# Tokens read turned from memory, and a norm's factors moved into the weights and behind the products

## The edit

The host hands over the tokens a second time, turned: each tile as 128 channels by 8 blocks by tokens. TensorE's turns of the tokens go, and so does VectorE's scaling of them; the raw tokens are still loaded, for the sums of squares alone. The norm's weights, one per channel, multiply the weights in both steps of their split, which therefore runs in pieces of one block of channels (256 columns, 512 for the gates) with a factor for each partition. The inverse root mean squares act later: on queries, values and gates as a factor in the copies out of PSUM, on keys of branch a in the rope tables, on keys of branch b by a VectorE multiply in PSUM ahead of their split (`scale_b`, three to a unit). For the keys a row of these factors is made by nine turns (`turn_rows`). The slots of the two key weights now hold half of the channels of both branches each, so that both come free behind the last product of keys b. TensorE begins with 34 turns of the identity that nobody reads. The own rows come fourth, the queries of unit 0 stand fourth among its products, and the order of work in units 0 and 1 is changed on all engines; in units 2 to 7 little is moved.

```diff
-LOADS_BEHIND = {1: (0, 1), 3: (2,), 5: (3,)}
-SPLITS_BEHIND = {0: (0, 1), 2: (2,), 3: (3,)}
-FIRST_ORDER = (4, 5, 2, 3, 0, 1)
+WARM_TURNS = 34
+FIRST_ORDER = (4, 5, 0, 1, 2, 3)
...
-    (13, 1): [("turn", "u", "q", 0)],
-    (14, 1): [("scores", "u", "A0", 0)],
-    (15, 1): [("scores", "u", "A1", 0)],
+    (5, 1): [("turn", "u", "q", 0)],
+    (13, 1): [("scores", "u", "A0", 0)],
+    (14, 1): [("scores", "u", "A1", 0)],
+    (15, 1): [("scores", "u", "B0", 0)],
 }
 
 PE_SECOND = {
-    (0, 1): [("scores", "w", "B0", 0)],
-    (1, 0): [("scores", "w", "B1", 0)],
+    (0, 1): [("scores", "w", "B1", 0)],
     (1, 1): [("turn", "w", "A", 0)],
...
-FIRST_PRODUCTS = [P_V, P_V + 1, P_V + 2, P_KA, P_KB, P_V + 3, P_KA + 1, P_KB + 1, P_V + 4, P_KA + 2, P_KB + 2, P_V + 5, P_Q, *range(P_V + 6, PRODUCTS)]
-TOKENS_FOR = {P_KA: 3, P_KB: 3, P_KA + 1: 6, P_KB + 1: 6, P_KA + 2: 8, P_KB + 2: 8, P_Q: KEY_TILES} | {P_V + t: t for t in range(KEY_TILES)}
-TURN_BEHIND = {P_V: 2, P_V + 1: 3, P_V + 2: 4, P_KA: 5, P_KB: 6, P_V + 3: 7, P_KB + 1: 8, P_V + 4: 9}
+FIRST_PRODUCTS = [P_V, P_V + 1, P_V + 2, P_Q, P_V + 3, P_KA, P_KB, P_V + 4, P_KA + 1, P_KB + 1, P_KA + 2, P_KB + 2, *range(P_V + 5, PRODUCTS)]
+OWN = 3
+NORM_ORDER = ("meta", 0, 1, "q", *range(2, SEQ // P))
+NORM_OF = [t if t < OWN else t + 1 for t in range(KEY_TILES)]
+TOKENS_FOR = {P_KA: 3, P_KB: 3, P_KA + 1: 6, P_KB + 1: 6, P_KA + 2: 8, P_KB + 2: 8} | {P_V + t: t for t in range(KEY_TILES)}
+TOKENS_FOR = {p: NORM_OF[t] for p, t in TOKENS_FOR.items()} | {P_Q: OWN}
+ROWS_BEHIND = {(P_KB, 1): 0, (P_KA + 2, 0): 1, (P_KB + 2, 0): 2}
+ROW_TILES = ((0, 4), (4, 7), (7, KEY_TILES))
...
+    def slot_parts(n):
+
+        u, i = (UNITS, 0) if n >= FIRST_GATE else divmod(n, UNIT_SLOTS)
+        if u == 0:
+            i = FIRST_ORDER[i]
+        if u == UNITS:
+            k0, step = KT // GATE_SLOTS * ((n - FIRST_GATE) % GATE_SLOTS), BANK
+        else:
+            k0, step = KT // 2 * (i % 2), 2 * P
+        return [(k0 + m, slice(m * step, (m + 1) * step)) for m in range(SLOT // step)]
...
-        return {S_Q: (w_used, 2 * u + 1), S_Q + 1: (q_done, u + 1), S_KA: (ka_done, 3 * u + 3), S_KB: (kb_done, 3 * u + 3),
+        return {S_Q: (w_used, 2 * u + 1), S_Q + 1: (q_done, u + 1), S_K: (kb_done, 3 * u + 3), S_K + 1: (kb_done, 3 * u + 3),
...
+        def load_turned(n):
+            t = norm_tiles[n]
+            src = a["rows_turned"] if t == "q" else a["meta_turned"] if t == "meta" else a["x_turned"][t]
+            if n >= 6:
+                sp.wait_ge(n_lo_done, 2 * (n - 5) + 2)
+            sp.dma_start(turned_tokens(n) if n else first_tile[:, :], blocks(src) if n else src).then_inc(xt_loaded[n], 16)
...
+        load_turned(0)
+        load_w(0)
+        load_x(0)
+        load_w(1)
+        load_turned(1)
+        load_turned(2)
+        load_w(2)
+        load_w(3)
+        load_turned(3)
+        load_x(1)
+        load_turned(4)
+        load_x(2)
+        load_w(4)
+        load_w(5)
+        load_x(3)
+        load_turned(5)
+        sp.dma_start(cos_q[:, :], a["cos_q"]).then_inc(q_tables, 16)
+        sp.dma_start(sin_q[:, :], a["sin_q"]).then_inc(q_tables, 16)
+        load_x(4)
+        load_tables(0)
...
-        def turn_tokens(n):
-
-            m = norm_place(norm_tiles[n])[1]
-            pe.wait_ge(scaled, n + 1)
-            for half in range(2):
-                if n >= 2:
-                    pe.wait_ge(n_lo_done, 2 * (n - 2) + half + 1)
-                for x in range(4):
-                    kt = half * 4 + x
-                    mm = pe.transpose(ps[:, N_BANKS[n % 2][half], x * P:x * P + m],
-                                      x_bufs[n][0:m, kt * P:(kt + 1) * P], ident[0:m, 0:m])
-                mm.then_inc(n_turned, 1)
+        def warm():
+
+            pe.wait_ge(ident_made, 1)
+            for _ in range(WARM_TURNS):
+                pe.transpose(ps[:, T_BANK, 0:P], ident[:, :], ident[:, :])
+
+        def turn_rows(g):
+
+            first, end = ROW_TILES[g]
+            pe.wait_ge(rooted, NORM_OF[end - 1] + 1)
+            if g == 2:
+                pe.wait_ge(row_scaled, 1)
+            for t in range(first, end):
+                m, c = META if t == 0 else P, key_col(t) - key_col(first)
+                mm = pe.transpose(ps[:, ROW_BANKS[g], c:c + m], rstd_of(t, m).broadcast_to([m, P]), ident[0:m, 0:m])
+            mm.then_inc(row_turned, 1)
...
-        turn_tokens(0)
-        turn_tokens(1)
+        warm()
...
-                if u == 0 and half and p in TURN_BEHIND:
-                    turn_tokens(TURN_BEHIND[p])
+                if u == 0 and (p, half) in ROWS_BEHIND:
+                    turn_rows(ROWS_BEHIND[p, half])
...
         def tokens_high(n):
-            m = norm_place(norm_tiles[n])[1]
+            act.wait_ge(xt_loaded[n], 16)
             for half in range(2):
-                act.wait_ge(n_turned, 2 * n + half + 1)
-                act.activation(normed(n, 0, half),
-                               ps[:, N_BANKS[n % 2][half], :].rearrange("p (k c) -> p k c", c=P)[:, :, 0:m],
-                               ACT.Copy).then_inc(n_hi_done, 1)
+                act.activation(normed(n, 0, half), turned_tokens(n)[:, half * 4:half * 4 + 4, :], ACT.Copy).then_inc(n_hi_done, 1)
...
-            act.activation(w_hi[:, place(n), :], raw(n)[0], ACT.Copy).then_inc(w_hi_done, 1)
+            for k, c in slot_parts(n):
+                act.activation(w_hi[:, place(n), c], raw(n)[0][:, c], ACT.Copy, scale=g_turned[:, k:k + 1]).then_inc(w_hi_done, 1)
...
-        def scale(n):
-            m = norm_place(norm_tiles[n])[1]
-            dve.wait_ge(rooted, n + 1)
-            dve.scalar_tensor_tensor(out=x_bufs[n][0:m, :], in0=x_bufs[n][0:m, :], scalar=n_rstd[0:m, n:n + 1],
-                                     in1=gain[0:m, :], op0=ALU.mult, op1=ALU.mult).then_inc(scaled, 1)
-
         def tokens_low(n):
-            m = norm_place(norm_tiles[n])[1]
             for half in range(2):
                 dve.wait_ge(n_hi_done, 2 * n + half + 1)
-                dve.tensor_tensor(normed(n, 1, half),
-                                  ps[:, N_BANKS[n % 2][half], :].rearrange("p (k c) -> p k c", c=P)[:, :, 0:m],
-                                  normed(n, 0, half), ALU.subtract).then_inc(n_lo_done, 1)
+                dve.tensor_tensor(normed(n, 1, half), turned_tokens(n)[:, half * 4:half * 4 + 4, :], normed(n, 0, half),
+                                  ALU.subtract).then_inc(n_lo_done, 1)
+
+        def scale_rows(g):
+
+            c0, n = row_columns(g)
+            dve.wait_ge(row_turned, g + 1)
+            dve.wait_ge(k_tables[g], 2 * 16)
+            row = ps[:, ROW_BANKS[g], 0:n]
+            for table in (cos, sin):
+                last = dve.tensor_tensor(table[:, c0:c0 + n], table[:, c0:c0 + n], row, ALU.mult)
+            last.then_inc(row_scaled, 1)
+
+        def copy_rows(g):
+
+            c0, n = row_columns(g)
+            dve.wait_ge(row_turned, g + 1)
+            dve.tensor_copy(rstd_row[:, c0:c0 + n], ps[:, ROW_BANKS[g], 0:n]).then_inc(row_copied, 1)
+
+        def scale_b(u, c):
+            j, (k0, n) = 3 * u + c, K_CHUNKS[c]
+            dve.wait_ge(kb_done, j + 1)
+            if u == 0:
+                dve.wait_ge(row_copied, c + 1)
+            bank = ps[:, product_no(u, P_KB + c) % 3, 0:n]
+            dve.tensor_tensor(bank, bank, rstd_row[:, k0:k0 + n], ALU.mult).then_inc(kb_scaled, 1)
 
         def split(n):
             if n >= N_SLOTS:
                 return
-            dve.wait_ge(w_hi_done, n + 1)
-            dve.tensor_tensor(w_lo[:, place(n), :], raw(n)[0], w_hi[:, place(n), :], ALU.subtract).then_inc(w_lo_done, 1)
+            for m, (k, c) in enumerate(slot_parts(n)):
+                dve.wait_ge(w_hi_done, parts_before(n) + m + 1)
+                last = dve.scalar_tensor_tensor(out=w_lo[:, place(n), c], in0=raw(n)[0][:, c], scalar=g_turned[:, k:k + 1],
+                                                in1=w_hi[:, place(n), c], op0=ALU.mult, op1=ALU.subtract)
+            last.then_inc(w_lo_done, 1)
...
-            dve.tensor_tensor(v[0:m, t, :, 1, :], value_sums(u, t).rearrange("p (b c) -> p b c", c=HD),
-                              v[0:m, t, :, 0, :], ALU.subtract).then_inc(v_lo_done, 1)
+            dve.scalar_tensor_tensor(out=v[0:m, t, :, 1, :], in0=value_sums(u, t).rearrange("p (b c) -> p b c", c=HD), scalar=rstd_of(t, m),
+                                     in1=v[0:m, t, :, 0, :], op0=ALU.mult, op1=ALU.subtract).then_inc(v_lo_done, 1)
...
         for u in range(2, UNITS):
             w, first = u - 1, UNIT_SLOTS * u
             turned_low(w, "A", 2)
-            split(first + S_KA)
+            split(first + S_K)
+            split(first + S_K + 1)
             scan(w, "B1")
-            split(first + S_KB)
             turned_low(w, "B0", 0)
             split(first + S_V)
             turned_low(w, "B0", 1)
...
+def turned(x):
+
+    return x.reshape(-1, KT, P).transpose(2, 1, 0).reshape(P, -1)
...
```

(113 more changed lines are left out.)

252 lines of the change are left out of this document (146 added, 106 removed).

## The program it belongs to

```python
h = jnp.concatenate([meta, x], axis=1)                 # 16 + 1024 tokens, D_MODEL 1024
hn = rmsnorm(h, norm_mix_g[layer])                     # x * rsqrt(mean(x*x) + eps) * g
proj = hn @ w_in[layer]                                # 1024 x 8192
qa, ka, va, qb, kb, vb, ga, gb = jnp.split(proj, split_idx, axis=-1)
# qa, ka: rope; branch a: softmax attention in pairs of heads, minus lam times the second
# branch b: stick-breaking attention (log-sigmoids, a reversed cumulative sum)
merged = jax.nn.sigmoid(ga) * (oa @ w_out_a[layer]) + jax.nn.sigmoid(gb) * (ob @ w_out_b[layer])
h = h + merged @ w_out[layer]
hm = rmsnorm(h, norm_mlp_g[layer])
h = h + jnp.square(jax.nn.relu(hm @ w_up[layer])) @ w_down[layer]
```

## The kernel as it stood

| what | value |
|---|---|
| time, median of 3 runs | 709.79 us (707.94 to 768.51) |
| span of the profiled execution, slowest core (core 4) | 705.4 us |
| spans of all cores | 695.2 to 705.4 us |
| mean granted clock, core 4 / core 0 | 0.954 / 0.998 |
| TensorE busy, span | 677.9 us, 96% |
| VectorE busy | 507.1 us, 72% |
| ScalarE busy | 393.0 us, 56% |
| GpSimd busy | 102.1 us, 14% |
| chain that ended last | TensorE 69%, issue 21%, VectorE 5%, DMA 2% |
| bytes moved by DMA | 93.90 MB |
| DMA share, 0 to 10, 10 to 20, 20 to 30, 30 to 40 us | 0.76, 0.98, 0.94, 0.69 |
| VectorE busy in the 60 us from 60 to 120 us | 50.8 us |

### One profiled run, no edit

The page is one execution under the profiler, slowest core; times in us unless marked ns, Lnnn a source line. Parts: engine busy times, 40 slices in busy tenths (PEclk is TensorE's granted clock), DMA queues, the critical chain, the costliest instruction groups (busy, mean ns, idle before and its releaser), DMA issues.

```text
span 705.4 us, 11412 instructions; the slowest of 8 cores (695.2 to 705.4 us)
## 1 busy us (share of the span) xinstructions
PE 677.9 (96%) x4504; PEld 643.7 (91%) x4504; DVE 507.1 (72%) x709; ACT 393.0 (56%) x601; POOL 102.1 (14%) x104
## 2 busy tenths in 40 slices
PE   4999979999999999999999999999999999999995
PEld 3999879999999999999999999999988887888884
DVE  5877888566756766675676667568688899877773
ACT  5655644554554455455445545544568766766661
POOL 2210140042014004201400420140020100000000
PEclk9999999999999999999999999999998888888887
DMA  8912223015102301510240151023699899999980
GB/s 273 316 44 85 81 71 105 3 32 153 57 2 81 120 11 33 145 34 1 81 123 8 33 144 35 1 81 100 188 320 282 246 268 311 287 297 300 279 263 30
DMA packets 23845, 93.90 MB, mean 133 GB/s; under 512 B 4576, under 2 KB 7648, under 8 KB 18160
## 3 DMA queue, kind: packets, MB, share of 16 engines
q1 hardware_dynamic: 23792, 93.17, 43.7%
HBM read 88.37 MB, written 0.52 MB: 126 GB/s over the span
## 4 chain that ended last, share of the span: by engine, by line
PE 69%; issue 21%; DVE 5%; DMA 2%; ACT 1%; SPq 1%; POOL 0%; POOLq 0%; ACTq 0%
PE banks L546 9%; PE banks L547 9%; PE banks L548 8%; PE banks L526 8%; PE banks L525 8%; PE banks L527 8%; PE banks L604 3%; PE banks L627 2%; PE banks L585 2%; PE banks L586 2%; DVE w_lo L981 1%; DMA w_raw<-in_w_units 1%; PE banks L471 1%; DVE k_stack L999 1%; PE banks L622 1%
## 5 line engine op out<-in xcount | busy, mean ns | idle before, releaser
L546 PE MATMUL banks<-w_lo,hn_hi 128*128 128x256 f32 (+1 forms) x520 | 146.9, 282 | 0.5 <-DVE w_lo L981 0.5
L547 PE MATMUL banks<-w_hi,hn_lo 128*128 128x256 f32 (+1 forms) x520 | 146.3, 281 | 0.0
L548 PE MATMUL banks<-w_hi,hn_hi 128*128 128x256 f32 (+1 forms) x520 | 146.2, 281 | 0.0
L525 PE MATMUL banks<-hn_hi,w_lo 128*128 128x344 f32 (+1 forms) x384 | 124.8, 325 | 0.0
L526 PE MATMUL banks<-hn_lo,w_hi 128*128 128x344 f32 (+1 forms) x384 | 123.3, 321 | 0.0
L527 PE MATMUL banks<-hn_hi,w_hi 128*128 128x344 f32 (+1 forms) x384 | 122.9, 320 | 0.0
L546 PEld LDWEIGHTS banks<-w_lo,hn_hi 128*128 128x128 f32 (+1 forms) x520 | 97.0, 187 | 1.4 <-issue 0.9
L548 PEld LDWEIGHTS banks<-w_hi,hn_hi 128*128 128x128 f32 (+1 forms) x520 | 97.4, 187 | 0.3
L547 PEld LDWEIGHTS banks<-w_hi,hn_lo 128*128 128x128 f32 (+1 forms) x520 | 97.1, 187 | 0.2
L981 DVE TENSOR_TENSOR w_lo<-w_raw,w_hi 128x1024 fp32r<-128x1024 f32 x58 | 73.8, 1276 | 10.4 <-ACT w_hi L680 10.0
L525 PEld LDWEIGHTS banks<-hn_hi,w_lo 128*128 128x128 f32 x384 | 72.2, 188 | 0.0
(11 more groups left out here) (219 smaller groups left out, 1477.9 us busy)
## 6 DMA issues: line engine op xcount, KB each, us to landing
hn_raw<-in_w_rows SPq DMA_DIRECT2D x32, 1024.0 KB, 11.9
w_raw<-in_w_units SPq DMA_DIRECT2D x58, 512.0 KB, 4.4
f_raw<-in_w_rows SPq DMA_DIRECT2D x10, 1024.0 KB, 9.9
att<-in_x SPq DMA_DIRECT2D x6, 512.0 KB, 11.6
rope<-rope SPq DMA_DIRECT2D x64, 43.0 KB, 1.9
first_raw<-in_w_rows SPq DMA_DIRECT2D x2, 1024.0 KB, 6.1
rope<-in_w_units SPq DMA_DIRECT2D x3, 512.0 KB, 6.4
mask<-in_w_units SPq DMA_DIRECT2D x3, 512.0 KB, 5.6
```

The source lines that it names most:

```text
L525: pe.matmul(out, lo(slot, k, P), x_hi, start=(k == 0), stop=False)
L546: pe.matmul(out, x_hi, lo(slot, k % 4, 2 * P), start=(k == 0), stop=False)
L547: pe.matmul(out, x_lo, hi(slot, k % 4, 2 * P), start=False, stop=False)
L548: mm = pe.matmul(out, x_hi, hi(slot, k % 4, 2 * P), start=False, stop=(k == KT - 1))
```

## On the chip

Slower: a run takes 0.86% more time than it did.

The changed kernel takes 713.69 us (median of 15 runs, 712.78 to 719.09) against 708.64 us for the kernel before (15 runs): a ratio of 1.0086, 95% interval 1.0070 to 1.0102. It is 6 us slower by the ratio (5 by the medians), where 11 us less were forecast.

A forecast was written before the change was run, and what follows sets the result against it. TensorE, busy for 96% of the span, was taken to bound the kernel. The terms 3.7 + 6.3 - 1.2 + 3.5 - 1 gave 11.3 us less, so 698 us, 80% range 690 to 707.

The forecast's parts named there:

- 12.3 us were to be gained up to the queries of unit 2: Start and units 0 and 1: 3.7 us from an earlier start, 6.3 less 1.2 from turns, 3.5 from reordering.
- 1 us allowed behind them: Later units: 1 us lost to key weights that come free later, most of VectorE's extra work being hidden.
- the first product would start at 9.5 instead of 13.19 us: Kernel start: without sum of squares, scaling and turn ahead of it, the first product comes 3.7 us earlier.
- the turns of the tokens leave TensorE's list: TensorE's list: eight further turns of tokens go, 6.3 us less, against about 1.2 us for nine turns of factors.
- the reordering saves 3.5 us in units 0 and 1: The two reordered units: taking queries ahead saves about 3.5 us of TensorE's 3.2 and 2.4 us waits for low parts.
- VectorE's added time: Each unit: splits in pieces and three multiplies of keys b add some 4 us of VectorE work, mostly hidden.
- a way to the other side: Whole kernel: later waits of TensorE and a delayed unit 0 eat the gain and give 712 us.
- the ring of slots: Seven later units: together with the longer path of keys b, it makes TensorE wait 2 us in each.
- the longer path of keys b: Seven later units: multiply, copy, subtract; together with the ring of slots, it makes TensorE wait 2 us in each.
- the second reading of the tokens: Kernel start: loading the tokens a second time delays unit 0 by 5 us.

## Afterwards

### Why the prediction was wrong, and what the main cause is

The main cause of the measured outcome: keys b got a VectorE step that ScalarE must wait for, in a stretch of the unit that the change had at the same time filled with both splits of the next queries' weights. In the unit read, the first mask came from VectorE 36.2 us behind the unit's queries instead of 33.8, and the first values were late by as much, which is more than the slack there was; TensorE waited three times in it. A unit takes 62.8 to 63.5 us instead of 61.7. With the 18 multiplies of units 2 to 7 put in place of by instructions of the same length that nothing waits for, the unit is back at 61.8 us and the kernel at 708.37 us, ratio 1.0010 to the kernel before (0.9984 to 1.0037), where the changed kernel has 1.0086. With the multiply put into the kernel before, that kernel stays at ratio 1.0002: it takes both, the dependence and the fuller stretch behind it.

That is why the kernel is slower than before. That it isn't faster even without the dependence is a second miss of the forecast, of about the same size: 12.3 us were to be gained up to the queries of unit 2, and 2.6 were (9.7 us missing), against 1 us allowed behind them, where 9.3 were lost (8.3 us missing). Point by point:

- That the first product would start at 9.5 instead of 13.19 us, 3.7 us earlier, was right: 9.41 us on core 6, a median of 4.9 us earlier over six cores, and at full clock.
- That the turns of the tokens leave TensorE's list, 6.3 us less against 1.2 us for the turns of the factors, was about right for the list and wrong for the time. On core 1 the stretch from the first product to the queries of unit 1 went from 65.3 to 66.0 us; waits in it, by the distances between starts, rose from 3.3 to 7.9 us. That leaves 62.0 and 58.1 us of other time, and the latter has one more head's scores in it (1.0 us): 4.9 us less. But the 4.6 us of new waits were not in the sum. The largest, 3.2 to 4.0 us by core, is for the third chunk of keys a. Its swap between partitions goes by DMA; on core 6 it was issued from 53.33 us on, behind the lambdas and the mask, and VectorE had it only at 61.27 us. Moved ahead, it made the mask late instead, and the time did not change (713.76 us). The forecast took it that work taken off a list shortens the stretch; here the loads and VectorE stood right behind.
- That the reordering saves 3.5 us in units 0 and 1 was wrong. The wait for the queries' low part did go (3.3 us on core 6, 1.5 on core 1). In its place came 2.5 us for turned scores (at 101.2 us on core 1) and 1.5 us for values (at 125.6). Unit 1 went from 71.5 to 73.2 us on core 1, though one head's scores had left it.
- Half clock was in no term. Between 20 us and the queries of unit 2 the changed kernel ran at half clock for 3.4 to 10.2 us on the six cores, the kernel before on one of them, for 3.4 us. Half of that time is lost: an estimate of 1.7 to 5.1 us from these granted clocks. The rest of the 9.7 us is the new waits above; no run shows what the first units would gain with them gone.
- The 1 us allowed for the later units is the step that turned a gain into a loss. VectorE's added time was priced at 4 us a unit and was 6 (41.1 us before and 47.2 us after in one unit); but the forecast was right that the time alone hides: at 46.8 us of VectorE work the unit takes 61.8 us. What was missing is that the multiply makes a chain through two in-order lists, and that the splits moved. It was priced by its share of busy time, 72%, where it should have been asked at what moment TensorE needs the mask and the first values. The cost was 6.5 us between the queries of units 2 and 7 (median of six cores).
- 2.4 us more were lost from there to the end of the gates, in no term either. With the dependence out these still took 92.3 to 96.1 us from the queries of unit 7, against 91.3 to 93.1 before, so the multiply is not the cause. On every core with the splits in pieces TensorE waited 2.4 us for one slot of weights, one piece of which took 2.51 instead of 0.72 us beside a multiply of GpSimd; with whole splits the wait was 0.3 us or less, but longer ones for turned scores came behind it, and the stretch as a whole stayed above the kernel before on most cores. What bounds it then stays open.
- The forecast named a way to the other side: the ring of slots and the longer path of keys b make TensorE wait 2 us in each of the seven later units, the second reading of the tokens costs 5 us at the start, 712 us in all. These terms add up to 19 us, which on the forecast's 698 is 717 and not 712, so that 712 lies near the measured 713.7 us is in part luck. The path of keys b is what happened, at 1.3 us a unit. The ring of slots by itself is not: with the new slots kept and the multiply left out a unit took 61.8 us. The first product was not late; that the second reading has a part in the late swap is not shown.

### What to carry to other kernels

A factor moved behind a product is cheap if it rides on an instruction that is there already, as here on the values, whose copies took 463 instead of 378 ns on ScalarE and 477 instead of 417 ns on VectorE; where it needs an instruction of its own ahead of another engine's copy, look at the moment at which the list's next consumer needs its result, not at the engine's busy share. When two engines hand a tile back and forth, lay side by side, relative to a mark in the unit, when each result that TensorE waits for is made in both versions: here the first mask of a unit, 33.8 us behind its queries in one version and 36.2 in the other, shows at once what 72 against 76% of busy time hides. And work taken from the bounding engine at the start is worth only as much as loads and the other engines are ahead.

### What the runs showed of the hardware

A wait of some microseconds can cost twice. Behind TensorE's idle time of 61.7 to 65.5 us core 6 of the changed kernel ran at half the clock (1.2 instead of 2.4 GHz) to about 70.8 us. Two stretches (width, busy us with instructions in brackets for PE, PEld, DVE, ACT, POOL, then the granted clock, DMA share and GB/s):

```profile
62.00:65.00 3.00, 0.00 (x0) 0.00 (x0) 2.37 (x6) 1.52 (x4) 0.55 (x1) 0.83 0.78 310
65.00:70.00 5.00, 4.45 (x20) 4.45 (x21) 4.91 (x10) 3.11 (x8) 0.00 (x0) 0.50 0.06 11
```

Products of 256 columns took 0.41 us there instead of 0.28, in steps of 0.21 instead of 0.12 us. Not every core had it: cores 3 and 5 kept a mean of 1.00 from 55 to 75 us behind a wait of the same kind (3.2 and 3.6 us). Near 105 us, behind a wait of 2.5 us in unit 1, seven of the eight cores were at 0.50: on core 1 from 103.8 to 107.2 us, with 14 matmuls in that stretch where core 1 of the kernel before, at 1.00, has 25.

How often a core fell to 0.81 for long differed between kernels that ran on the same chip: in the changed kernel with its weights split in whole slots 18 of 32 core spans had a mean clock of at most 0.975, and 22 of 48 with the multiply of keys b left out besides, against 2 of 32 with only a load moved, 6 of 40 with only that multiply left out and 4 of 56 for the kernel before. The first two lack the norm's weights, so their numbers are others; that the numbers are the reason was not tested. The Trainium skill, "TensorE: Matmul & The Clock Gate", section "Seeing it yourself", tells of a limiter by current that takes a die to 13 of 16 clock pulses (81.2%) and that depends on the data; the 0.81 of the trace agrees in size. In the profiled execution with whole splits both dies had it at once, for some 160 us on each core, and it ended while TensorE went on as before.

An instruction of VectorE can take four times its length beside GpSimd. In unit 1 of the changed kernel, core 6, VectorE's and GpSimd's rows:

```profile
98.89 2.11 DVE L1091 TENSOR_TENSOR rope<-rope,tables 128x344 f32<-128x344 f32 x1
```
```profile
98.60 2.02 POOL L1436 TENSOR_TENSOR att<-att 128x1039 f32<-128x1039 f32 x1 [3.35 <-DVE att L1176]
```

The same multiply takes 0.52 us at 301.42 us, with no GpSimd work beside it; here it ended at 101.00 us, 0.4 us behind GpSimd's. The kernel before has such rows too (1.87 us at 93.54 us, core 6). What it costs depends on who waits: in the gates of the changed kernel such an instruction, 2.51 instead of 0.72 us, stands in front of a wait of TensorE of 2.4 us on every core. The Trainium skill, "SBUF — State Buffer", section "SBUF: two separate sides", states that a VectorE instruction with two SBUF inputs and a GpSimd instruction that reads SBUF hold a port pair one at a time, the other blocked for the whole instruction; this pair of rows agrees.
